# A hybrid decoder layer on eight cores: positions and forget weights load first, two heavy tiles run third by third, own rows follow, exponentials alternate with squares of raw rows

## The chip, the cores and the metric

The kernel runs on the 8 cores of one Trainium2 chip, each with its own engines: TensorE (matrix products, PE), VectorE (DVE), ScalarE (ACT), GpSimd (POOL), and SyncE (SP), which issues all loads and stores here. The cores do not talk to each other; each computes 128 of the 1024 prompt positions and one of the 8 sample sequences. The metric is the time of the slowest core in microseconds (us) on the device.

## The reference, cut to what matters

One layer of a hybrid decoder, run for a prompt of 1024 positions and for 8 samples of 8 positions, with D = 1024 and a combined projection of 13312 columns:

```python
xn = rmsnorm(x, norm_pre);  z = xn @ w_in        # columns split into q, k, v, gates ...
# A: three dilated attentions (windows 128, 512, 2048; dilation 1, 4, 16), merged by softmax
#    denominators:  p = exp(scores - lse);  o = p @ v;  out_A = sum_g softmax(lse)_g * o_g
# B: f = lb + (1 - lb) * sigmoid(bf);  S_t = diag(f_t) S_(t-1) + (1 - f_t) (x) i_t;  o_t = S_t^T q_t
#    8 heads of 128 x 128, each output normed
# C: trailing means over 2, 4, 8, 16 positions minus the token, mixed per group
merged = gate_A * (yA @ w_br_a) + gate_B * (yB @ w_br_b) + gate_C * (yC @ w_br_c)
y = x + rmsnorm(merged @ w_out, norm_post)
```

The outputs also hold new keys and values, the final states of B and the last pooling rows. All of it is float32.

## The kernel before, in words

Each core takes the 1024 positions that end with its own 128 (zeros ahead of the prompt's start), newest first, behind its 8 sample rows: 1032 columns, features on partitions, in four quarters of 258 columns (`x_raw(0..3)`). It needs all 1032 normed columns for the forget gates and the inputs of branch B, and its own 152 columns (`xg`: 16 of history, 128 own, 8 sample) for all else.

**Two kinds of products.** *Light* ones take raw float32 weights over the own columns (`light`, in weight quarters of 512 KB, two rows of 128 features each). *Heavy* ones run over all columns with weights and positions split into a high and a low half, `w_hi`/`w_lo` and parts 0 and 1 of `xc`, in three passes. ScalarE rounds the high half (`hi_upto`, `high`), VectorE or GpSimd subtracts for the low half (`lo_upto`, `x_low`); `by_vector` says which of them takes which weight quarter. The weights stream through 8 slots in the order of `stream()`; five slots hold split quarters.

**The opening (stage 1).** Every quarter of the positions passes: load, squares on ScalarE (`square`), column sums by TensorE against ones (`squares`), root on ScalarE (`root`), reciprocal and eight products with the gain on VectorE, high half on ScalarE, low half on VectorE. `x_ready` counts low halves. Before, the own rows come first: their squares, their sum, their root `rstd_o`, and the light queries `bq0` and `bq1` are computed between the quarters; then come the heavy tiles of `bf0`, the forget gates of heads 0 to 3. A heavy tile is one head: three thirds of 344 columns, in three banks of PSUM. Tile 0 ran third by third, waiting for `x_ready` 2, 3 and 4; the others have the thirds inside. Behind tile h TensorE transposes the decayed keys of head h-1 (`turn`), and behind tile 3 come the value tiles of `bi0` (`rows_of`), which wait for each quarter's low half.

**Who waits for whom there.** ScalarE's sigmoids of a tile (`gates`) free its banks; VectorE turns them into decayed keys by a scan; `keys` copies the transposed keys. GpSimd makes low halves of weights and of the own columns (`own_hl`, from `xf`), strictly in order.

**The attention part.** Positions are grouped in four classes by position modulo 4; scores of all groups stand in `prob[:, j, :]`, j = 0 to 3, and the sample's in `prob_s`. VectorE takes the maximum of a class (`most`), ScalarE the exponential with its sum, VectorE the reciprocal and the scaling (`share`); TensorE then waits for all five (`p_ready`), transposes the weights, and multiplies them with the raw rows of x (`x_r`, 4 MB, loaded in this part). The raw rows are normed through `rms_r`, a root of the sum of squares of each row: eight squares on ScalarE with sums, one for the sample, and two roots. VectorE waits for them (`rms_root`) ahead of scaling the transposes.

The order on each engine is written out by hand, one program per engine; semaphores are the only ties between them.

Of the kernel before, what the change touches and what calls it, by code (L numbers as in the profile page):

```python
# [25 lines left out]
P = 128  # L26
# [4 lines left out]
TB = 8  # L31
# [37 lines left out]
SCRATCH = 1024  # L69
SLO = 32  # L70
# [52 lines left out]
def stream():  # L123
# [8 lines left out]
    def whole(w, e):  # L132
        return [(w, 2 * q, 512 * e) for q in range(4)]

    u = [("bq0", cols(COL_BQ)), ("bq1", cols(COL_BQ + 512)),
         ("bf0", cols(COL_BF)), ("bi0", cols(COL_BI)), ("bf1", cols(COL_BF + 512)), ("bi1", cols(COL_BI + 512)),
# [20 lines left out]
def by_vector(name, q):  # L157

    return name in ("bf0", "ak0", "av0") and q % 2 == 1


def build_program(ins, outs):
# [4 lines left out]
    with ctx:  # L167
# [21 lines left out]
        ident = sb("ident", (P, P))  # L189
        ones = sb("ones", (P, P))  # L190
        eps = sb("eps", (P, 1))
        g_pre = sb("g_pre", (P, KO))
        g_post = sb("g_post", (P, KO))
        lb = sb("lower_bound", (P, BH))
        one_lb = sb("one_minus_lower_bound", (P, BH))
        h_norm = sb("h_norm", (P, 1))
        p_scale = sb("p_scale", (P, CG))
# [200 lines left out]
        def first_tile_of(pe, name, regions):  # L398


            for i, (label, out, x, ready) in enumerate(regions):
                ready(pe)
                for k in range(KO):
                    if i == 0 and k % 2 == 0:
                        wait_lo(pe, first(name) + k // 2)
                    for w, part in PASSES:
                        mm = pe.matmul(out, w_tile(w, name, k, 0), x(k)[:, part, :], start=(k == 0 and w is w_hi and part == 0),
                                       stop=(k == KO - 1 and w is w_lo))
                steps.mark(mm, label)
# [75 lines left out]
        with ExitStack() as scope:  # L485
# [3 lines left out]
            lg = sb("s1_lb", (P, BH), F32, scope)  # L489
# [20 lines left out]
            N_CONST = 6  # L510
# [22 lines left out]
            banks.go_round((0, 1), (2, 3, 4, 5, 6, 7, 2, 3))  # L533
            with nc.Block() as block:  # L534
                @block.tensor
                def _(pe):
# [11 lines left out]
                    pe.wait_ge(own_sq, 1)  # L548
                    bank = banks.take(pe, ("ssq", "own"))
                    for k in range(KO):  # L550
                        mm = pe.matmul(bank[:, 0:XO], ones[:, :], own_squares[:, k, :], start=(k == 0), stop=(k == KO - 1))
                    steps.mark(mm, ("ssq", "own"))
                    pe.wait_ge(xg_ready, 1)
                    gained = lambda k: xg[:, k, HIST:XO]
                    light_quarter(pe, "bq0", 0, gained)
                    squares(0)
                    light_quarter(pe, "bq0", 1, gained)
                    light_quarter(pe, "bq0", 2, gained)
                    squares(1)
                    light_quarter(pe, "bq0", 3, gained)  # L560
                    squares(2)
                    light_quarter(pe, "bq1", 0, gained)
                    squares(3)
                    for q in range(1, 4):
                        light_quarter(pe, "bq1", q, gained)
                    banks.go_round((4, 5, 0, 1, 6, 2, 3))
# [12 lines left out]
                    def state_sum(blk, m):  # L579
# [5 lines left out]
                        for h in range(4):  # L585
# [6 lines left out]
                    x_parts_in = [lambda pe: pe.wait_ge(x_ready, 2), lambda pe: pe.wait_ge(x_ready, 3),  # L592
                                  lambda pe: pe.wait_ge(x_ready, 4)]
                    for blk in range(2):
                        f, v = f"bf{blk}", f"bi{blk}"
                        for m in range(4):
                            h = 4 * blk + m
                            three = [banks.take(pe, ("f", h, b)) for b in range(3)]
                            if h == 0:
# [23 lines left out]
                def _(act):  # L623
                    ch = Chain(act, "act")

                    def square(c):
                        act.wait_ge(x_in[c], 16)
                        if c == 1:
                            steps.wait(act, ("ssq", "own"))
# [21 lines left out]
                    square(0)  # L651
                    root(0)
                    square(1)
                    root(1)
                    square(2)
                    high(0)
                    root(2)
# [1306 lines left out]
```

## Time and profile before

| | us |
|---|---|
| runs, median of 3 (lowest, highest) | 664.23 (661.6, 691.77) |
| the profiled execution | 665.96 |
| its span, slowest core (core 3) | 664.4 |
| spans of the eight cores | 654.4 to 664.4 |
| TensorE busy in the span | 601.1 (90%) |
| VectorE, ScalarE, GpSimd busy | 213.6, 165.6, 83.1 |
| first DMA issue; first heavy matmul | 1.06; 54.10 |

The median holds one execution of 691.77, in which some cores ran at a lower clock. The profile is of the slowest core of one execution, in microseconds from its first instruction. An engine's name stands for its busy time; "waits" tell for whom an engine stood idle; PEclk is TensorE's granted clock as a share of full, DMA share the mean busy share of 16 DMA engines. A row that tells of several instructions has their count behind an x.

### The profile page before, as it was taken

To read this page: it belongs to the slowest core of one execution; us is meant where nothing else is said; L and a number is where in the kernel's file an instruction comes from. 1 tells how busy PE (TensorE), PEld (TensorE's weight loads), DVE (VectorE), ACT (ScalarE), POOL (GpSimd) and SP (SyncE) were. 2 spreads that over 40 slices of the span, in tenths; PEclk is the share of its full clock that TensorE was granted. 3 is DMA by queue.
4 is the path that set the end of the run, shared out by engine and by line. 5 is a ranking of instruction groups with operands and counts; after the bars stand their busy time and mean duration, and the time that the engine had idled before them with its cause. 6 is when DMAs were issued, how large, how long until landed. Compare 5 with 4: busy or idle time off the path is not lost. (4 is left out here: it accounts for less than half of the span.)

```text
span 664.4 us, 11336 instructions; the slowest of 8 cores (654.4 to 664.4 us)
## 1 busy us (share of the span) xinstructions
PE 601.1 (90%) x4358; PEld 562.6 (85%) x4358; DVE 213.6 (32%) x378; ACT 165.6 (25%) x314; POOL 83.1 (13%) x41
## 2 busy tenths in 40 slices
PE   3974999999999999899996999999199999889994
PEld 3874999888999888799995999997189999889994
DVE  1489435100153200365361112242353132131214
ACT  3333314101213210020531101423762230101002
POOL 0003404010424000010010000060071400000000
PEclk9977999999999999899999899999779899989998
DMA  7974213000312100365299635676660043999910
GB/s 200 243 268 140 83 32 96 1 33 0 96 34 58 39 0 1 97 197 187 74 138 299 219 91 173 214 212 197 197 208 1 18 127 83 302 342 312 331 51 34
DMA packets 35668, 90.14 MB, mean 136 GB/s; under 512 B 5520, under 2 KB 16016, under 8 KB 35488
## 3 DMA queue, kind: packets, MB, share of 16 engines
q1 hardware_dynamic: 35616, 89.42, 44.9%
q8 instruction: 36, 0.59, 0.4%
q14 instruction: 16, 0.13, 0.1%
HBM read 86.07 MB, written 3.34 MB: 135 GB/s over the span
## 5 line engine op out<-in xcount | busy, mean ns | idle before, releaser
L386 PE MATMUL psum<-xf,w_raw 128*128 128x136 f32 (+1 forms) x896 | 110.6, 284 | 3.5 <-PEq L534 2.1
L386 PEld LDWEIGHTS psum<-xf,w_raw 128*128 128x128 f32 x896 | 107.7, 192 | 5.0 <-issue 4.6
L364 POOL TENSOR_TENSOR w_lo<-w_raw,w_hi 128x1024 fp32r<-128x1024 f32 x26 | 67.3, 2599 | 197.1 <-ACT w_hi L355 196.8
L435 PE MATMUL psum<-w_hi,xc 128*128 128x512 f32 x224 | 73.8, 401 | 0.0
L420 PE MATMUL psum<-xc,w_hi 128*128 128x344 f32 x336 | 62.2, 320 | 0.0
L420 PEld LDWEIGHTS psum<-xc,w_hi 128*128 128x128 f32 x336 | 54.4, 188 | 0.2
L435 PEld LDWEIGHTS psum<-w_hi,xc 128*128 128x128 f32 x224 | 42.1, 188 | 9.5
L435 PE MATMUL psum<-w_lo,xc 128*128 128x512 f32 x112 | 44.3, 395 | 0.0
L355 ACT ACTIVATE w_hi<-w_raw 128x1024 fp32r<-128x1024 f32 x32 | 32.9, 1056 | 37.4 <-PE psum L1371 15.3
L1228 PE MATMUL psum<-xc,a_q_keys 128*128 128x256 f32 (+1 forms) x192 | 39.4, 388 | 0.0
L420 PE MATMUL psum<-xc,w_lo 128*128 128x344 f32 x168 | 35.4, 318 | 0.0
L1228 PEld LDWEIGHTS psum<-xc,a_q_keys 128*128 128x128 f32 x192 | 33.9, 213 | 1.8
L386 PE MATMUL psum<-y_branches,w_raw 128*128 128x136 f32 x192 | 27.0, 304 | 8.1 <-DMA w_raw<-in_weights 8.1
L386 PEld LDWEIGHTS psum<-y_branches,w_raw 128*128 128x128 f32 x192 | 26.0, 212 | 9.5 <-issue 9.5
L453 DVE COPY b_area<-psum 8x512 f32<-8x512 f32 x2 | 1.4, 682 | 100.9 <-PE psum L445 100.9
L420 PEld LDWEIGHTS psum<-xc,w_lo 128*128 128x128 f32 x168 | 28.0, 188 | 0.0
L718 ACT ACTIVATE s_area<-psum 128x512 f32<-128x512 f32 x14 | 8.4, 601 | 76.8 <-PE psum L435 76.8
L1371 PE MATMUL psum<-a_x_u,w_hi 128*128 128x272 f32 x128 | 26.9, 309 | 0.0
L1575 DVE TENSOR_TENSOR a_q_keys<-psum,a_q_keys 128x512 fp32r<-128x512 f32 x16 | 11.1, 692 | 45.4 <-ACT a_q_keys L1421 45.4
L1343 PE MATMUL psum<-a_prob_t,a_x_rows 128*128 128x128 f32 x128 | 24.9, 276 | 0.4 <-ACT a_prob_t_sample L1464 0.4
L435 PEld LDWEIGHTS psum<-w_lo,xc 128*128 128x128 f32 x112 | 21.1, 189 | 4.4
L1345 PE MATMUL psum<-a_prob_t,a_x_rows 128*128 128x128 f32 x128 | 24.7, 275 | 0.0
(264 smaller groups left out, 935.2 us busy)
## 6 DMA issues: line engine op xcount, KB each, us to landing
w_raw<-in_weights SPq DMA_DIRECT2D x112, 512.0 KB, 6.9
w_raw_more<-in_weights SPq DMA_DIRECT2D x24, 512.0 KB, 15.6
s_area<-in_x_c SPq DMA_DIRECT2D x4, 1032.0 KB, 13.6
a_x_rows<-in_x_r SPq DMA_DIRECT2D x4, 1024.0 KB, 14.9
a_v_cached<-in_v_cached SPq DMA_DIRECT2D x1, 1280.0 KB, 8.2
a_k_cached<-in_k_cached SPq DMA_DIRECT2D x2, 512.0 KB, 10.6
a_mask<-in_mask_core SPq DMA_DIRECT2D x1, 720.0 KB, 11.4
y_branches<-in_x_o SPq DMA_DIRECT2D x1, 608.0 KB, 4.7
```

Of the source, the lines that this page charges most:

```text
L355: act.activation(w_hi[:, s % NQ, :, :], raw_of(n), ACT.Copy).then_inc(hi_ready, 1)
L364: eng.tensor_tensor(w_lo[:, s, :, :], raw_of(n), w_hi[:, s, :, :].bitcast(F32), ALU.subtract).then_inc(lo_ready[who], 1)
L386: mm = pe.matmul(light_banks[name, m][:, 0:x(k).shape[-1]], raw_of(n)[:, k % 2, m * P:(m + 1) * P], x(k), start=(k == 0), stop=(k == 2 * n ...
L420: mm = pe.matmul(out, w_tile(w, name, k, m), x(k)[:, part, :], start=(k == 0 and w is w_hi and part == 0 and not shared), stop=(k == KO - ...
L435: mm = pe.matmul(out, x(k)[:, part, :], w_row(w, name, k), start=(k == 0 and w is w_hi and part == 0), stop=(k == KO - 1 and part == 1))
L453: ch.link(dve.tensor_copy(dst, bank[SLO:SLO + TB, :]))
L718: banks.free(act.activation(dst, bank[:, :], ACT.Copy), ("v", blk, m))
L1228: mm = pe.matmul(out, q2[(k + KO * (2 - g)) % Q2][:, w, j * P:(j + 1) * P], xc[:, k, part, c:c + CLS * n - CLS + 1:CLS], start=(k == 0 and ...
L1343: pe.matmul(out[:, :, j, :], x_r[:, 2 * j, k * P:(k + 1) * P], pt[g][:, 0, j * P:(j + 1) * P], start=True, stop=False)
L1345: mm = pe.matmul(out[:, :, j, :], x_r[:, 2 * j + 1, k * P:(k + 1) * P], pt[g][:, 1, j * P:(j + 1) * P], start=False, stop=True)
L1371: mm = pe.matmul(own[m][:, 0:2 * NEW].rearrange("p (a n) -> p a n", a=2), w_tile(w, u, k, m), xu[:, k, part, 0:m + 2:m + 1, :], start=(k = ...
L1575: banks.free(dve.tensor_tensor(q2[i % Q2][:, 1, :].rearrange(form, j=CLS, h=AH), bank.rearrange("p (h j i) -> p h j i", h=AH, j=CLS), q2[i ...
```

## The change

Four things change.

1. **What loads first.** The positions now lie in memory quarter by quarter, so one quarter is 128 rows of 8256 bytes; before, it was 1024 rows of 1032 bytes. Six small constants are packed into one list, `packed`, of which 29 columns load behind the first quarter and the identity later. The order is quarter 0, list, quarter 1, two quarters of `bf0`, quarter 2, two of `bf0`, quarter 3, and then the own rows.
2. **Two heavy tiles third by third.** `opening` runs each third of tiles 0 and 1 of `bf0` as soon as its positions are split. Only then come the own sum, `bq0`, the turn of head 0, and `bq1`. The four low halves of `bf0` are all VectorE's.
3. **Own rows follow.** The own root stands behind the sigmoids of head 1, the own split behind the keys of head 1. The round of PSUM banks changes.
4. **Exponentials and squares.** Each exponential of a class is followed by two squares of raw rows; the sample's square and the two roots come last. Of the near values' weights (`av0`) VectorE takes quarters 0 and 1 instead of 1 and 3.

```diff
-    return name in ("bf0", "ak0", "av0") and q % 2 == 1
+    return name == "bf0" or name == "ak0" and q % 2 == 1 or (name, q) in (("av0", 0), ("av0", 1))
...
+                    for c in range(4):
+                        squares(c)
+                    banks.go_round((0, 1, 2, 3, 4, 5, 6))
+
+                    def opening():
+
+                        three = {m: [banks.take(pe, ("f", m, b)) for b in range(3)] for m in range(2)}
+                        for b in range(3):
+                            pe.wait_ge(x_ready, b + 2)
+                            for m in range(2):
+                                part_of_tile(pe, "bf0", m, (("f", m, b), three[m][b][:, 0:THIRD],
+                                                            x_cols(b * THIRD, (b + 1) * THIRD)))
+                        pe.wait_ge(own_sq, 1)
+                        bank = banks.take(pe, ("ssq", "own"), LONG)
...
+                        pe.wait_ge(xg_ready, 1)
+                        gained = lambda k: xg[:, k, HIST:XO]
+                        light(pe, "bq0", gained)
+                        turn(0)
+                        light(pe, "bq1", gained)
...
                     for blk in range(2):
                         f, v = f"bf{blk}", f"bi{blk}"
                         for m in range(4):
-                            hi_upto(act, last(f) + (0, 1, 1, 4)[m])
+                            hi_upto(act, first(v) + ((0, 0, 1, 4), (0, 1, 1, 4))[blk][m])
                             gates(4 * blk + m)
+                            if (blk, m) == (0, 1):
+                                own_parts()
                             if m > 0:
                                 keys(4 * blk + m - 1)
+                            if (blk, m) == (0, 2):
+                                own_split()
...
+                    for c in range(4):
+                        sp.dma_start(x_raw(c), A["x_c"][c, :, :, :]).then_inc(x_in[c], 16)
+                        if c == 0:
+                            sp.dma_start(packed[:, 0:SMALL], A["packed"][:, 0:SMALL]).then_inc(g_in, 16)
+                        load_upto(sp, (0, 2, 4, 4)[c])
                     sp.dma_start(xg, A["x_o"]).then_inc(own_in, 16)
...
                 for j in range(CLS + 1):
                     act.wait_ge(max_ready, j + 1)
                     x = prob[:, j, :] if j < CLS else prob_s[:, :]
                     act.activation(x, x, ACT.Exp, bias=mx[:, j:j + 1], scale=SCALE, accum_out=den[:, j:j + 1])\
                         .then_inc(exp_ready, 1)
+                    if j == 0:
+                        for q in range(4):
+                            act.wait_ge(x_r_in[q], 16)
+                    if j < CLS:
+                        row_squares(2 * j)
+                        row_squares(2 * j + 1)
```

`part_of_tile` is the old first tile's inner loop for one third; `own_parts` takes the own root, `own_split` waits for `xf` and makes the own high halves and the sample's. In the first block of heads, the first weight quarter of `bi0` is rounded one tile later than before.

**The order on VectorE in the opening.** Before, from quarter 1's low half on (`xc` is a low half of positions, `s_area` the products with the gain, `s_rstd` the reciprocal), without the eight rows of `bq0` that stand behind the first of these:

```order
L531 TENSOR_TENSOR xc<-s_area,xc 128x8x258
...
L781 RECIPROCAL s_rstd<-s_rstd 128x258
L783 SCALAR_TENSOR_TENSOR s_area<-s_area,g_pre,s_rstd 128x258 x8
L531 TENSOR_TENSOR xc<-s_area,xc 128x8x258
L781 RECIPROCAL s_rstd<-s_rstd 128x258
L783 SCALAR_TENSOR_TENSOR s_area<-s_area,g_pre,s_rstd 128x258 x8
L531 TENSOR_TENSOR xc<-s_area,xc 128x8x258 x2
L364 TENSOR_TENSOR w_lo<-w_raw,w_hi 128x1024 x2
```

Now, from VectorE's third instruction on:

```order
L363 TENSOR_TENSOR w_lo<-w_raw,w_hi 128x1024 x2
L783 RECIPROCAL s_rstd<-s_rstd 128x258
L788 SCALAR_TENSOR_TENSOR s_area<-s_area,packed,s_rstd 128x258 x8
L783 RECIPROCAL s_rstd<-s_rstd 128x258
L788 SCALAR_TENSOR_TENSOR s_area<-s_area,packed,s_rstd 128x258 x8
L528 TENSOR_TENSOR xc<-s_area,xc 128x8x258 x2
L363 TENSOR_TENSOR w_lo<-w_raw,w_hi 128x1024 x2
L783 RECIPROCAL s_rstd<-s_rstd 128x258
L788 SCALAR_TENSOR_TENSOR s_area<-s_area,packed,s_rstd 128x258 x8
L783 RECIPROCAL s_rstd<-s_rstd 128x258
L528 TENSOR_TENSOR xc<-s_area,xc 128x8x258
L788 SCALAR_TENSOR_TENSOR s_area<-s_area,packed,s_rstd 128x258 x8
```

The low weight halves moved from the end of the chain to two places inside it, and there are four instead of two.

**The order on ScalarE around the own rows.** Before, right ahead of the sigmoids of head 0 (`x_own_hi_lo` is the own high half, `s_lb_exp` an exponential for the lower bound):

```order
L643 ACTIVATE xc<-s_area 128x8x258
L355 ACTIVATE w_hi<-w_raw 128x1024 x2
L667 ACTIVATE x_own_hi_lo<-xf 128x8x128
L668 ACTIVATE x_sample<-xf 128x8x32
L672 ACTIVATE s_lb_exp<-s_lb 128x8
```

Now, from the own root on (`s_rstd_own`; the L693 to L700 rows are the sigmoids of head 2, the L685 rows the keys of heads 0 and 1):

```order
L665 ACTIVATE s_rstd_own<-psum,eps 128x152
L685 ACTIVATE s_area<-psum 128x4x128
L685 ACTIVATE s_area<-psum 128x3x128
L354 ACTIVATE w_hi<-w_raw 128x1024
L693 ACTIVATE b_area<-psum 128x8
L695 ACTIVATE b_area<-psum 128x128
L700 ACTIVATE s_area<-psum 128x208
L700 ACTIVATE s_area<-psum 128x344 x2
L685 ACTIVATE s_area<-psum 128x4x128
L685 ACTIVATE s_area<-psum 128x3x128
L672 ACTIVATE x_own_hi_lo<-xf 128x8x128
L673 ACTIVATE x_sample<-xf 128x8x32
```

The own high half moved from ahead of all sigmoids to behind those of head 2 and the keys of head 1, and the own root stands between sigmoids.

**The order on ScalarE in the attention part.** Before, behind the last weight quarter of the near values:

```order
L1444 ACTIVATE y_branches,a_rows_rms<-a_x_rows 128x1024 x8
L1445 ACTIVATE y_branches,a_rows_rms_sample<-a_x_rows_sample 8x1024
L1446 ACTIVATE a_rows_rms<-a_rows_rms,eps 128x8
L1447 ACTIVATE a_rows_rms_sample<-a_rows_rms_sample,eps 8x1
L1451 ACTIVATE a_prob,a_sum<-a_prob,a_max 128x672 x4
L1451 ACTIVATE a_prob_sample,a_sum<-a_prob_sample,a_max 128x664
```

Now:

```order
L1472 ACTIVATE a_prob,a_sum<-a_prob,a_max 128x672
L1467 ACTIVATE y_branches,a_rows_rms<-a_x_rows 128x1024 x2
L1472 ACTIVATE a_prob,a_sum<-a_prob,a_max 128x672
L1467 ACTIVATE y_branches,a_rows_rms<-a_x_rows 128x1024 x2
L1472 ACTIVATE a_prob,a_sum<-a_prob,a_max 128x672
L1467 ACTIVATE y_branches,a_rows_rms<-a_x_rows 128x1024 x2
L1472 ACTIVATE a_prob,a_sum<-a_prob,a_max 128x672
L1467 ACTIVATE y_branches,a_rows_rms<-a_x_rows 128x1024 x2
L1472 ACTIVATE a_prob_sample,a_sum<-a_prob_sample,a_max 128x664
L1481 ACTIVATE y_branches,a_rows_rms_sample<-a_x_rows_sample 8x1024
L1482 ACTIVATE a_rows_rms<-a_rows_rms,eps 128x8
L1483 ACTIVATE a_rows_rms_sample<-a_rows_rms_sample,eps 8x1
```

Four of the five exponentials moved ahead of squares; the roots moved behind the last exponential.

## Rows read from the trace of the kernel before

**Rows 1.** Waits of TensorE, whole span: total us, times, longest us.

```profile
PE psum L1317 <- DVE a_prob_sample L1630: 14.5, 1, 14.5
PE psum L407 <- DVE w_lo L364: 8.8, 1, 8.8
```

**Rows 2.** Windows: us, PE, PEld, DVE, ACT, POOL busy (instructions), PEclk, DMA share, GB/s.

```profile
0.00:30.00 30.00, 18.60 (x96) 16.86 (x96) 7.79 (x13) 7.62 (x8) 0.20 (x4) 0.94 0.85 217
...
364.00:366.00 2.00, 1.94 (x20) 1.59 (x21) 0.43 (x1) 0.00 (x0) 0.00 (x0) 0.50 0.98 352
```

**Rows 3.** DMA view of 565 to 600 us, in which weights are loaded.

```profile
DMA packets 3246, 11.34 MB, mean 324 GB/s; under 512 B 360, under 2 KB 360, under 8 KB 3243
```

**Rows 4.** Groups by line, ScalarE, 0 to 66 us: busy us, mean ns.

```profile
L632 ACT ACTIVATE b_area<-s_area 128x2064 f32<-128x2064 f32 x4 | 7.7, 1920 | 2.8 <-DMA s_area<-in_x_c 2.8
...
L643 ACT ACTIVATE xc<-s_area 128x2064 fp32r<-128x2064 f32 x4 | 7.7, 1918 | 3.8 <-DVEq L787 3.8
...
L355 ACT ACTIVATE w_hi<-w_raw 128x1024 fp32r<-128x1024 f32 x4 | 4.0, 1044 | 0.0
...
L638 ACT ACTIVATE s_rstd<-psum,eps 128x258 f32<-128x258 f32 x4 | 1.9, 479 | 20.8 <-PE psum L543 20.8
```

**Rows 5.** Order of time, VectorE, 20 to 40 us: start us, us, what.

```profile
22.54 1.77 DVE L781 RECIPROCAL s_rstd<-s_rstd 128x258 f32<-128x258 f32 x1 [9.48 <-ACT s_rstd L638]
...
24.42 3.27 DVE L783 SCALAR_TENSOR_TENSOR s_area<-s_area,g_pre,s_rstd 128x258 f32<-128x258 f32 x8
...
35.67 2.31 DVE L531 TENSOR_TENSOR xc<-s_area,xc 128x2064 fp32r<-128x2064 f32 x1 [0.27 <-DVE s_area L783]
```

**Rows 6.** Tile w_raw, 0 to 70 us: duration ns min/median/max, first and last start.

```profile
L364 DVE TENSOR_TENSOR w_lo<-w_raw,w_hi x2: 1212/2287/3362, 60.5 to 63.8; 128x1024 fp32r<-128x1024 f32 x2
```

**Rows 7.** Order of time, TensorE, 0 to 135 us.

```profile
18.21 3.65 PE L543 MATMUL psum<-b_area,ones 128*128 128x258 f32 x16
...
22.16 3.94 PE L386 MATMUL psum<-y_branches,w_raw 128*128 128x136 f32 x32 [0.29 <-DMA w_raw<-in_weights]
...
76.78 1.12 PE L420 MATMUL psum<-xc,w_hi 128*128 128x344 f32 x6
...
88.11 0.93 PE L575 MATMUL psum<-ident,s_area 128*128 128x128 f32 x7
88.79 1.19 PE L420 MATMUL psum<-xc,w_hi 128*128 128x344 f32 x6
...
112.92 0.47 PE L435 MATMUL psum<-w_hi,xc 128*128 128x512 f32 x1
...
118.59 0.93 PE L575 MATMUL psum<-ident,s_area 128*128 128x128 f32 x7
```

**Rows 8.** Order of time, ScalarE, 75 to 430 us.

```profile
101.25 1.03 ACT L679 ACTIVATE s_area<-psum 128x512 f32<-128x512 f32 x2
...
283.31 1.28 ACT L958 ACT_TABLE_LOAD   x1 [14.93 <-PE psum L386]
...
329.26 1.10 ACT L987 ACTIVATE b_k<-b_area 128x1088 f32<-128x1088 f32 x1
```

**Rows 9.** Order of time, GpSimd, 65 to 260 us.

```profile
69.22 2.40 POOL L733 TENSOR_TENSOR x_own_hi_lo<-xf,x_own_hi_lo 128x1024 fp32r<-128x1024 f32 x1 [6.40 <-ACT x_sample L668]
...
71.84 0.95 POOL L737 MEMSET b_area<- 128x1024 f32 x1
78.59 4.09 POOL L364 TENSOR_TENSOR w_lo<-w_raw,w_hi 128x1024 fp32r<-128x1024 f32 x1 [5.80 <-ACT w_hi L355]
```

**Rows 10.** Order of time, ScalarE and TensorE in the attention part.

```profile
461.15 1.06 ACT L1444 ACTIVATE y_branches<-a_x_rows 128x1024 f32<-128x1024 f32 x1 [8.55 <-DMA a_x_rows<-in_x_r]
...
471.10 1.06 ACT L1445 ACTIVATE y_branches<-a_x_rows_sample 8x1024 f32<-8x1024 f32 x1
...
474.15 0.86 ACT L1451 ACTIVATE a_prob<-a_prob,a_max 128x672 f32<-128x672 f32 x1
...
481.62 1.10 ACT L1455 ACTIVATE a_x_u<-xf 128x1088 fp32r<-128x1088 f32 x1
...
489.88 0.46 PE L1343 MATMUL psum<-a_prob_t,a_x_rows 128*128 128x128 f32 x2 [0.40 <-ACT a_prob_t_sample L1464]
```

More of the change, by code:

```diff
@@ L69 @@
 SCRATCH = 1024
+SMALL = 3 * KO + CG + 1
 SLO = 32
@@ L396, in build_program, with part_of_tile @@
         started = set()
[L398 to L409, printed above, removed]
+        def part_of_tile(pe, name, m, region):
+            label, out, x = region
+            for k in range(KO):
+                if m == 0 and k % 2 == 0:
+                    wait_lo(pe, first(name) + k // 2)
+                for w, part in PASSES:
+                    mm = pe.matmul(out, w_tile(w, name, k, m), x(k)[:, part, :], start=(k == 0 and w is w_hi and part == 0),
+                                   stop=(k == KO - 1 and w is w_lo))
+            steps.mark(mm, label)
         def tile_of(pe, name, m, regions, end=False):
@@ L545, in squares @@
                         steps.mark(mm, ("ssq", c))
[L548 to L566, printed above, removed]
+                    for c in range(4):
[10 more added lines that the diff above has]
+                        bank = banks.take(pe, ("ssq", "own"), LONG)
+                        for k in range(KO):
+                            mm = pe.matmul(bank[:, 0:XO], ones[:, :], own_squares[:, k, :], start=(k == 0), stop=(k == KO - 1))
+                        steps.mark(mm, ("ssq", "own"))
+                        pe.wait_ge(xg_ready, 1)
[3 more added lines that the diff above has]
+                        light(pe, "bq1", gained)
                     def turn(h):
@@ L646, in _ @@
                     act.activation(rstd[0][:, 0:1], eps[:, :], ACT.Square)
+                    square(0)
+                    square(1)
+                    hi_upto(act, first("bf0") + 2)
+                    root(0)
+                    square(2)
+                    root(1)
+                    square(3)
+                    high(0)
+                    hi_upto(act, first("bf0") + 3)
+                    high(1)
+                    hi_upto(act, last("bf0"))
+                    root(2)
+                    high(2)
@@ L647, in _ @@
+                    root(3)
+                    high(3)
                     act.wait_ge(own_in, 16)
+                    steps.wait(act, ("ssq", 3))
                     act.activation(own_squares, xg, ACT.Square).then_inc(own_sq, 1)
-                    bank = banks.read(act, ("ssq", "own"))
-                    banks.free(act.activation(rstd_o[:, :], bank[:, 0:XO], ACT.Sqrt, bias=eps[:, :], scale=1.0 / D), ("ssq", "own"))
-                    square(0)
-                    root(0)
-                    square(1)
```

139 lines of the change are left out of this document (64 added, 75 removed).

## The prediction

> **What bounds the kernel now.** I read the waits of TensorE first. TensorE is busy for 90% of the span, so only the places where it waits can give time back. Two waits stand out [rows 1]: 14.5 us ahead of the transposes of the attention weights, and 8.8 us ahead of the first heavy tile. All other waits of its list are shorter, and those of the opening belong to the same stretch as the second. The clock comes next: after a wait of 4.6 us the granted clock is 0.50 of full (1.2 instead of 2.4 GHz) in the stretch behind it [rows 2], so a wait costs more than its length. Where one new wait of several us arises I charge 2 us more for the slow restart, an estimate: four to five us at half speed lose about half of that.
>
> The change touches both waits. I work each out on the old kernel's own scale of time, as if all ahead of it stood still.
>
> **The opening: when do the positions land?** The last quarter of the positions is now behind 4 x 1032 KB of positions and 4 x 512 KB of weights, 6.3 MB. The old opening moved 217 GB/s over its first 30 us [rows 2]; at that pace the last quarter lands at 29.2 us. Later loads of 4 KB rows run at 324 GB/s [rows 3]; 6.3 MB take 19.5 us, and with 2.5 us until the first bytes flow (an estimate; the first issue stands at 1.06 us) that is 22. The positions' rows grow from 1 KB to 8 KB, so they become like the weights: I take 23.5, near the quick end, and keep 22 and 29.2. The Trainium skill (DMA: Bandwidth & Descriptors, Specifications) gives 512 bytes as enough for line rate; by that the longer rows bring nothing, and the landing would stay at the 29.2 of the old pace. That is the first rival below.
>
> **The chain from there.** ScalarE squares the last quarter (1.9 us), then makes the high half of quarter 0 (1.9), rounds a weight quarter (1.0) and makes the high half of quarter 1 (1.9) [rows 4]; VectorE makes its low half (2.3) [rows 5]. 23.5 + 9.0 and 0.4 of handing over: the first third is ready at 32.9. Then VectorE in its new order: two low weight halves of 1.2 us [rows 6], a reciprocal (1.8) and the eight products of quarter 2 (3.3, and 0.3 of waiting for them) [rows 5]: 40.7. ScalarE: high half 1.9, root 0.5 [rows 4]: 43.1. VectorE: reciprocal 1.8, low half of quarter 2, 2.3 [rows 5]: 47.2. This releases the second third. Quarter 3 needs 3.6 + 1.9 + 2.3 more and is there at 55.0, before the second third has been computed.
>
> From 47.2 TensorE has no wait that I can find. A heavy tile takes 11.3 us (76.78 to 88.11) [rows 7], so two thirds of two tiles are 15.1; 2.0 for the slow restart, since it has waited since about 42.7; the sum of own squares 2.2 (16 passes of 152 columns, scaled from 3.65 us for 16 of 258); four times 3.94 for the 128 passes of the two light queries' tiles, 15.8; seven transposes 0.7 [rows 7]. Tile 2 begins at 83.0, and I add 0.6 for handing over: 83.6. Before, it began at 88.8 [rows 7]. **Gain 5.2.** The first third, the four column sums and the loads of the light weights lie beside this chain; if VectorE were late with a low weight half, that cover would go, at 1.2 us each.
>
> **What the move makes late.** Own rows now follow. Their high half stands on ScalarE behind the sigmoids of tile 2 and the key copies of tile 1. Tile 2 ends 11.3 us after it began. There the sigmoids need their table again, because the own root has been put between sigmoids: a table load of 1.28 us, which in this kernel starts only after the wait ahead of it [rows 8]. Sigmoids and key copies end 2.2 us after the tile (102.28 less 100.12) [rows 8]; the two own copies are about 1.5. So GpSimd starts 16.3 us after tile 2's begin; it needs 3.6 for the own low half, the sample's and the clearing (69.22 to 72.79) and then four low weight halves, 2.4 each undisturbed and 4.1 where VectorE runs a long operation beside it [rows 9]. The last is ready at 29.7 undisturbed and at 33.1 with two disturbed. TensorE begins the first value tile 24.0 after tile 2's begin, takes 1.4 us a quarter (112.92 to 118.59), and so wants the last at 28.3 [rows 7]. Before, GpSimd had done the own half during tile 0. **Cost 1.4 to 4.8; I take 3.2,** since VectorE's scan falls beside part of it. Behind the value tiles are only state sums with slack. The Trainium skill (ScalarE: Activation LUTs, What ACT_TABLE_LOAD costs) charges about 2.7 us for each switch of a set, the load and a drain. By it the sum would be 1.4 worse here and 1.4 worse below. The trace does not bear out the drain: the first exponential and the first sigmoids start as the 1.28 us end.
>
> **The attention part.** The exponentials waited behind eight squares of raw rows and a sample's. Now the first exponential runs while the rows are still landing, and the squares start with their landing, which the change does not move: 461.15 [rows 10]. Eight squares take 9.95 us (461.15 to 471.10); four exponentials about 0.95 each with their sums read out, 3.8: the last one ends at 474.9, instead of 481.6 [rows 10]. Transposes could start 6.7 us earlier. But ScalarE must also do the sample's square 1.2, a table load 1.28 for the roots and the roots 0.5, now behind the exponentials: 477.9. From the end of the exponentials to the products with raw rows it was 8.26 us (481.62 to 489.88), of which 0.4 was waiting; ScalarE is what they wait for there [rows 10], with four weight roundings of 1.0 us each [rows 4] ahead of its copies. So the products start at 477.9 + 7.8 = 485.7: 4.2 earlier, not 6.7. TensorE, done with the transposes some 3 us before, restarts slowly: 1.8. **Gain 2.4;** bounds none and 6.7. The exchange of the four low halves of the near values between VectorE and GpSimd costs nothing: the 14.5 us wait behind them covers it.
>
> The small constants packed into one list shorten SP's issue; this is in the landing time.
>
> **Sum:** -5.2 + 3.2 - 2.4 = -4.4. The profiled execution took 665.96 us (span 664.4), 1.7 above the median of the runs, 664.23. From the median: **about 660 us.**
>
> **Rivals.**
> 1. *The positions land late.* If the longer rows are no quicker, landing at 29.2 instead of 23.5 makes the opening 0.5 us slower instead of 5.2 faster, and with the 3.2 of the low halves and the gain of 2.4 the kernel takes 665.5. It turns slower than before once the last quarter lands later than 27.9. For it: the old pace. Against it: that pace held small lists and 1 KB rows, while the DMA engines were 85% busy. Chance 0.18.
> 2. *No late low halves.* GpSimd runs undisturbed (1.4 instead of 3.2), neither restart is slow (2.0 and 1.8 saved): 654.4. For it: VectorE's scan could fall between GpSimd's operations. Against it: low clock stands behind every long wait I looked at. Chance 0.2.
> 3. *Each switch between exponential and square loads a table.* Eight more loads of 1.28 us, 10.2, put the products at 495.9, 6.0 later than before, and the sum at +4.0: 668. The Trainium skill (ScalarE: Activation LUTs, Table sets: the hidden batching unit) says to batch by set, not to alternate, which speaks against this order. Here a square runs behind a sigmoid with no load of its own [rows 8], so squares go with more than one set. Chance 0.05.
>
> **Numbers.** The forecast has 0.55, its own range 656 to 664; 0.02 is for what I have not seen. The range to hold 8 in 10 takes in most of rivals 1 and 2: 651 to 667. 2% of 664.23 is 13.3 us, about what a measurement here can tell from no change. Faster than 651 needs rival 2 together with the quick landing and the whole 6.7: 0.08. Slower than 677.5 needs rival 3 on top of rival 1: 0.02. The rest, 0.90, is within 2%.
>
> **What would show it.** Right: the last quarter's square near 23.5 us; tile 2's first matmul near 83.6; waits of TensorE on GpSimd's low halves in the first value tile, about 3 us in all; one table load ahead of the third sigmoids; the wait ahead of the transposes about 7.5 us long, and a new one of about 3 us on ScalarE's copy ahead of the products. Wrong: a square of positions after 28 us, table loads among the exponentials, or the value tile without a wait.

## The result, and the profile after

| | before | changed |
|---|---|---|
| median of the runs, us (lowest to highest) | 677.65 (659.87 to 691.77), 7 runs | 660.91 (656.28 to 672.49), 7 runs |
| ratio of the undisturbed runs | 1 | 0.9941, 95% interval 0.9912 to 0.997 |
| the profiled execution, us | 665.96 | 656.28 |
| spans of its cores, us | 654.4 to 664.4 | 645.6 to 654.8 |

Four of the seven executions before, three of the seven changed ones and, for reasons that are open, all eight of the changed kernel in one later session (1 of 11 of the kernel before there) hold neighbouring cores that ran 10 us or more longer at a lower granted clock, mostly near 0.92: the ratios leave such executions out, the two medians above hold them. The ratio is worth 3.9 us, where -4.4 was forecast. That the median of 660.91 lies beside the 660.0 of the forecast is luck, since its set and that of the kernel before hold such executions in different numbers. The sum came out near the ratio. Its two parts did not: the attention part brought more than was forecast, and the opening lost where a gain was forecast. The experiments below show both.

First the waits of TensorE in the changed kernel, on the core that the prediction was worked out on (total us, times, longest):

```profile
core 3 of [0, 1, 2, 3, 4, 5, 6, 7], span 651.7 us
PE psum L540 <- ACT b_area L628: 14.7, 3, 10.5
PE psum L1341 <- DVE a_prob_sample L1661: 9.7, 1, 9.7
PE psum L405 <- DVE xc L528: 8.1, 2, 4.8
...
PE psum L575 <- DVE s_area L845: 1.6, 1, 1.6
PE psum L1341 <- ACT a_v L1489: 1.4, 1, 1.4
PE psum L433 <- POOL w_lo L363: 1.1, 1, 1.1
PE psum L418 <- ACT s_area L700: 1.0, 1, 1.0
```

The first row is the column sums, which wait for the squares of the positions as these land. The 14.5 us ahead of the transposes of the attention weights [rows 1] are 9.7 (6.2 to 11.1 over the cores). The 8.8 us ahead of the first heavy tile [rows 1] have become 8.1 on the thirds. Four more waits are new: 1.1 us on GpSimd's low halves, 1.6 on VectorE's keys, 1.0 ahead of tile 3 on banks that the sigmoids free (L418), and 1.4 for a bank in the middle of the transposes (L1341 on the copies of the near values, L1489).

The opening in the order of time, same core (start us, us, what; in brackets the idle time before and what ended it), ScalarE, then TensorE, VectorE and GpSimd:

```profile
26.33 1.92 ACT L628 ACTIVATE b_area<-s_area 128x2064 f32<-128x2064 f32 x1 [4.63 <-DMA s_area<-in_x_c]
...
95.70 1.28 ACT L693 ACT_TABLE_LOAD   x1 [16.80 <-PE psum L418]
...
35.50 0.55 PE L405 MATMUL psum<-xc,w_hi 128*128 128x344 f32 x2 [3.27 <-DVE xc L528]
...
49.68 0.63 PE L405 MATMUL psum<-xc,w_hi 128*128 128x344 f32 x1 [4.83 <-DVE xc L528]
...
84.37 1.20 PE L418 MATMUL psum<-xc,w_hi 128*128 128x344 f32 x6
...
97.72 1.18 PE L418 MATMUL psum<-xc,w_hi 128*128 128x344 f32 x6 [1.03 <-ACT s_area L700]
...
115.49 0.47 PE L433 MATMUL psum<-w_hi,xc 128*128 128x512 f32 x1 [1.07 <-POOL w_lo L363]
...
118.68 0.96 PE L575 MATMUL psum<-packed,s_area 128*128 128x128 f32 x7 [1.57 <-DVE s_area L845]
...
99.30 2.02 DVE L843 TENSOR_TENSOR_SCAN s_area<-s_area,eps 128x896 f32<-128x896 f32 x1
...
110.50 2.62 DVE L842 TENSOR_SCALAR s_area<-s_area,one_minus_lower_bound,lower_bound 128x896 f32<-128x896 f32 x1 [4.86 <-ACT s_area L700]
113.22 4.01 DVE L843 TENSOR_TENSOR_SCAN s_area<-s_area,eps 128x896 f32<-128x896 f32 x1
...
105.51 9.84 POOL L363 TENSOR_TENSOR w_lo<-w_raw,w_hi 128x1024 fp32r<-128x1024 f32 x4
```

The last quarter's square starts at 26.33 (25.2 on the mean of the cores), the first third at 35.50, the second at 49.68, tile 2 at 84.37. But the transposes behind the first value tile start at 118.68, where they stood at 118.59 [rows 7]: all that was gained is lost between 84 and 118 us. The last three rows show a part of it that the prediction did not have. VectorE's scaling and scan, beside GpSimd's four low halves, take 2.62 and 4.01 us; one tile earlier the same two take 0.75 and 2.02. GpSimd hardly pays: its four take 9.84, 2.46 each where 2.40 is the time alone. Its last ends at 115.35 and the scan at 117.23, about the scan's own time later, so these rows fit a scan that stood until GpSimd had done.

One core is not enough here. These are means over the eight cores of a profiled execution, each read from that core's order of time:

| us | tile 2 begins | transposes behind the first value tile | first square of raw rows to the products with them |
|---|---|---|---|
| before | 86.3 | 116.1 | 28.1 |
| changed | 83.3 | 117.6 | 23.8 |
| changed, another session | 83.2 | 117.6 | 23.8 |

### The profile page after: what moved, and what is told of

The parts are those of the page before. It is cut to its first block and busy times, and to the rows that moved or that the text cites. A ratio compares the mean times of both kernels' runs of the same rounds, so it can differ in the third digit from the quotient of the medians.

```text
span 654.8 us, 11341 instructions; the slowest of 8 cores (645.6 to 654.8 us)
## 1 busy us (share of the span) xinstructions
PE 594.8 (91%) x4358; PEld 555.6 (85%) x4358; DVE 211.7 (32%) x380; ACT 167.2 (26%) x316; POOL 76.5 (12%) x39
## 5 line engine op out<-in xcount | busy, mean ns | idle before, releaser
L385 PE MATMUL psum<-xf,w_raw 128*128 128x136 f32 (+1 forms) x896 | 108.7, 281 | 3.3 <-PEq L531 2.1
L385 PEld LDWEIGHTS psum<-xf,w_raw 128*128 128x128 f32 x896 | 106.0, 190 | 4.6 <-issue 4.2
L363 POOL TENSOR_TENSOR w_lo<-w_raw,w_hi 128x1024 fp32r<-128x1024 f32 x24 | 59.3, 2486 | 114.6 <-ACT w_hi L354 114.5
L418 PE MATMUL psum<-xc,w_hi 128*128 128x344 f32 x288 | 53.4, 320 | 1.0 <-ACT s_area L700 1.0
L418 PEld LDWEIGHTS psum<-xc,w_hi 128*128 128x128 f32 x288 | 46.6, 188 | 1.4 <-issue 1.2
L405 PE MATMUL psum<-xc,w_hi 128*128 128x344 f32 x96 | 24.5, 341 | 9.6 <-DVE xc L528 9.6
L418 PE MATMUL psum<-xc,w_lo 128*128 128x344 f32 x144 | 30.3, 318 | 0.0
L540 PE MATMUL psum<-b_area,ones 128*128 128x258 f32 x64 | 17.0, 428 | 14.1 <-ACT b_area L628 14.1
L540 PEld LDWEIGHTS psum<-b_area,ones 128*128 128x128 f32 x64 | 13.6, 216 | 17.2 <-issue 14.9
L405 PEld LDWEIGHTS psum<-xc,w_hi 128*128 128x128 f32 x96 | 17.9, 204 | 10.2 <-issue 10.2
L1367 PE MATMUL psum<-a_prob_t,a_x_rows 128*128 128x128 f32 x128 | 24.9, 276 | 0.8 <-ACT a_prob_t_sample L1495 0.8
L1606 DVE TENSOR_TENSOR a_q_keys<-psum,a_q_keys 128x512 fp32r<-128x512 f32 x16 | 11.1, 692 | 43.3 <-ACT a_q_keys L1445 43.1
```

Of the source, the lines that this page charges most:

```text
L363: eng.tensor_tensor(w_lo[:, s, :, :], raw_of(n), w_hi[:, s, :, :].bitcast(F32), ALU.subtract).then_inc(lo_ready[who], 1)
L385: mm = pe.matmul(light_banks[name, m][:, 0:x(k).shape[-1]], raw_of(n)[:, k % 2, m * P:(m + 1) * P], x(k), start=(k == 0), stop=(k == 2 * n ...
L405: mm = pe.matmul(out, w_tile(w, name, k, m), x(k)[:, part, :], start=(k == 0 and w is w_hi and part == 0), stop=(k == KO - 1 and w is w_lo))
L418: mm = pe.matmul(out, w_tile(w, name, k, m), x(k)[:, part, :], start=(k == 0 and w is w_hi and part == 0 and not shared), stop=(k == KO - ...
L540: mm = pe.matmul(bank[:, 0:CHUNK], ones[:, :], x_squares(c)[:, k, :], start=(k == 0), stop=(k == KO - 1))
L1367: pe.matmul(out[:, :, j, :], x_r[:, 2 * j, k * P:(k + 1) * P], pt[g][:, 0, j * P:(j + 1) * P], start=True, stop=False)
```

## The experiments

Each ratio is to the kernel before, timed in the same session, with its 95% interval.

**Theory.** The attention part is the whole gain, since the slow restart that was charged to it does not arise. The opening loses, since its gain is 3 us on the mean and the late low halves cost 4.5. **Rivals:** the two parts as forecast (-2.0 and -2.4); the gain comes with the new order of loads; the landing does not depend on the length of rows.

### The two halves alone

`attn_only`: the kernel before with point 4 of the change alone: squares between the exponentials, as below, the sample's square and the roots behind both, and the exchange of the near values' low halves.

```diff
+                    if j < CLS:
+                        row_squares(2 * j)
+                        row_squares(2 * j + 1)
```

> The kernel before with only the attention part changed (the exponentials between the squares of the raw rows, the roots behind both, the near values' low halves exchanged). Theory after seeing the result: the attention part is the gain. Mean of the 8 cores: from the first square of raw rows to the products with raw rows 23.8 us instead of 28.1, the opening as before (turn of the third tile's successor, the transposes behind the first value tile, at 116.1), ratio 0.993 to 0.995. The prediction as written: 2.4 us of gain, ratio 0.9964. Rival: the gain of the whole change comes from the opening and the loads behind it, and this half alone gives 0.999 or more, because later loads hold TensorE up again.

Measured: 0.9936 (0.9913 to 0.9959); 23.8 us from the squares to the products, transposes behind the first value tile at 115.4.

`open_only`: the rest of the change, without that piece.

> The changed kernel with its attention part put back as before. Theory after seeing the result: averaged over the cores the opening alone gains nothing; the transposes behind the first value tile start at 117.6 (116.1 before), ratio 1.000 to 1.003. The prediction as written: gain 2.0 us, ratio 0.997. Rival: the 4 us that the changed kernel gained between 117 and 457 us belong to the new order of loads at the start; then this half alone gives 0.994 to 0.997 although its first 120 us are no shorter.

Measured: 1.0068 (1.0044 to 1.0093); tile 2 at 84.7, the transposes at 119.6. The theory held in sign and was too small in size: here the opening alone makes the kernel slower. The size goes with the clock of the session. The windows of core 3 (us, busy time of PE, PEld, DVE, ACT, POOL, then PEclk, DMA share, GB/s) show it, first in this run:

```profile
68.00:76.00 8.00, 8.00 (x71) 8.00 (x70) 2.68 (x10) 1.67 (x2) 0.00 (x0) 0.99 0.52 147
76.00:88.00 12.00, 12.00 (x84) 12.00 (x83) 6.97 (x14) 1.92 (x3) 0.00 (x0) 0.81 0.79 224
```

TensorE is busy without a break from 52 us on, the granted clock has been back at 1.00 since 56, and it falls to 0.81 for 12 us all the same. In this stretch the three profiled kernels with the new opening that were timed together (`open_only`, `short_rows`, `split_early`) had 0.81 to 0.95 on their cores, and `attn_only`, timed with them and with the old opening, 1.00 on all eight; what in the opening matters for it is open. The same kernel was run in another session (the record has chip number 8 for both, so a difference between chips is not shown):

> The changed kernel's opening alone, once more on another chip. Theory: of the 4.5 us that it lost in the first of these runs, some 2 came from a granted clock of 0.81 between 76 and 90 us, 30 us behind the wait for the second third; where the chip grants 1.00 there, tile 2 begins at 83.5, the transposes behind the first value tile start at 117.6 to 118.3, and the ratio is 1.002 to 1.004. Rival (the loss is in the order of work, whatever the clock): 1.0065 again.

```profile
68.00:76.00 8.00, 8.00 (x72) 8.00 (x71) 2.50 (x9) 1.67 (x2) 0.00 (x0) 1.00 0.41 135
76.00:88.00 12.00, 12.00 (x96) 12.00 (x95) 7.17 (x15) 1.92 (x3) 0.00 (x0) 1.00 0.85 261
```

Measured: 1.0023 (0.9996 to 1.0049), tile 2 at 83.4, the transposes at 117.8: as the theory had it. This interval holds 1, so only the first session shows the opening alone as slower. Beside it, in the same session, the whole change:

> The changed kernel, a third time, beside its opening alone. Theory: what it gains over the opening alone is the attention part's 0.64%, so 0.996 to 0.998 where the opening alone gives 1.003, and 1.000 where it gives 1.0065. Rival: the whole is better than its parts (0.994 with an opening that loses).

Measured: 0.9946 (0.9922 to 0.9971). The halves, 1.0023 and 0.9936, give 0.996 together, and the interval holds both that and the 0.994 of the rival, so a whole that is better than its parts is not excluded. The first ratio has come again.

A run before that was inconclusive:

> The changed kernel once more, on the chip of the runs that divide it. Theory: its two halves add up, 0.9936 for the attention part and 1.0068 for the opening give 1.000 (0.998 to 1.003); the 0.9941 of the first comparison was helped by a granted clock of 0.96 to 0.97 in its fast runs, which leaves the products behind the opening's waits undisturbed. Rival: the halves help each other (the attention's gain needs the earlier loads) and 0.994 comes again.

Measured: 1.0123 (1.0096 to 1.0151), but some cores of each of its runs had a mean clock near 0.92 (0.923 beside 0.970 in the profiled one), so this ratio speaks for neither theory. On the cores at 0.956 and above the 23.8 us from squares to products were as in the table.

### The length of the rows

`short_rows`: the changed kernel with the positions' list of before.

```diff
-                        sp.dma_start(x_raw(c), A["x_c"][c, :, :, :]).then_inc(x_in[c], 16)
+                        sp.dma_start(x_raw(c), A["x_c"][:, :, c * CHUNK:(c + 1) * CHUNK]).then_inc(x_in[c], 16)
```

> The changed kernel with the positions' list as before: 1032-byte rows instead of 8256, same order of loads and of work. The prediction: longer rows bring the last quarter's landing forward from about 29 to 23.5; so here its square starts at 28 to 30 us instead of 25.3 and tile 2 begins 3 to 5 us later (86 to 88 us), ratio to the kernel before 0.6% above that of the changed kernel. Rival (rows of 1 KB are no slower): square at 25.3, tile 2 at 83.5, same time as the changed kernel.

Measured: the last quarter's square at 28.9 to 34.6 (mean 31.5, where 25.2 stood), tile 2 at 90.6, ratio 1.0046 (1.0028 to 1.0064). Rival 1 falls. Windows of core 3, the changed kernel and then this run:

```profile
2.00:14.00 12.00, 3.50 (x8) 2.86 (x9) 0.00 (x0) 4.25 (x4) 0.00 (x0) 1.00 0.92 273
```

```profile
2.00:14.00 12.00, 1.02 (x3) 0.86 (x4) 0.00 (x0) 2.97 (x3) 0.00 (x0) 1.00 0.91 220
```

With the DMA engines equally busy on this core (0.92, 0.91), the loads of this stretch, positions and some weights, move 273 GB/s with positions in 8 KB rows and 220 with 1 KB rows; over the cores it is 263 to 292 (busy 0.91 to 0.97) and 214 to 228 (0.83 to 0.91). The Trainium skill (DMA: Bandwidth & Descriptors, Specifications) gives 512 bytes as enough for line rate; the trace does not agree. Tile 2 was 6 us later than in `open_only`, but the time rose by only 0.4%, some 3 us (1.0046 against an estimate of 1.0004, the product of the two halves timed beside it). Where the other 3 us went is not shown: at the first square of raw rows the profiles are still 5.7 us apart (466.7 and 461.1 on the mean).

### The late low halves

`split_early`: ScalarE makes the high halves of the own rows in its idle time.

```diff
-                            if (blk, m) == (0, 2):
-                                own_split()
+                            if (blk, m) == (0, 1):
+                                own_split()
```

> The changed kernel with one thing moved: ScalarE makes the high halves of the own rows and the sample's right after tile 0's key copies, where it is idle from 78 to 94.8 us, instead of behind tile 2's sigmoids. Theory (the late low halves cost about 4.4 us, through GpSimd and through VectorE working beside it): GpSimd starts the own low half at about 87 instead of 99.6 us; the waits of 1.1 us on its low halves and of 1.6 us on VectorE's difference go, VectorE's scaling and scan are back at 0.75 and 2.0 us; from tile 2's begin to the transposes behind the first value tile 31.5 us instead of 34.3 (29.8 before; the table load ahead of the sigmoids stays); ratio about 0.4% below that of the changed kernel. Rival (something else, as the clock, sets this stretch): still 33.5 or more and the same time. The prediction's 3.2 lies between them: 31.1 with the table load gone, 32 with it.

Measured: 0.9956 (0.994 to 0.9973) beside 1.0004 for the halves of the same session; from tile 2 to the transposes 31.8 us, 0.7 of it tile 2 itself at a lower clock (12.1 for 11.4). GpSimd on core 3:

```profile
89.23 2.38 POOL L743 TENSOR_TENSOR x_own_hi_lo<-xf,x_own_hi_lo 128x1024 fp32r<-128x1024 f32 x1 [88.54 <-ACT x_sample L673]
```

It starts 11 us earlier and takes 2.38 instead of 2.99 in the changed kernel. Of the three waits between tile 2 and the transposes one is left, 1.0 us at tile 3 behind the sigmoids and their table load. Then that load was moved too, and the last two low halves of the first weights given to GpSimd, which idles there (`open_best`, whose activation is a sigmoid of no use but to load the table):

```diff
+                                act.activation(rstd[0][:, 0:1], eps[:, :], ACT.Sigmoid)
...
-    return name == "bf0" or name == "ak0" and q % 2 == 1 or (name, q) in (("av0", 0), ("av0", 1))
+    return name == "bf0" and q < 2 or name == "ak0" and q % 2 == 1 or (name, q) in (("av0", 0), ("av0", 1))
```

> The changed kernel with its opening mended in three places: the own rows split early (as in the run before), the sigmoids' table loaded in ScalarE's idle time ahead of tile 2's end, and the low halves of the last two quarters of the first weights on GpSimd, idle there, instead of VectorE. Theory (VectorE's chain sets the second third, the table load stands ahead of the sigmoids): second third released 2.4 us earlier (46 instead of 48.5), tile 2 at 82.2 instead of 84.6, from there to the transposes behind the first value tile 30.5 instead of 31.8; ratio 0.5% below the run with the early split, 0.991. Rival (GpSimd beside VectorE slows both): second third as before or later, ratio 0.994 to 0.996.

Measured: 0.9891 (0.9848 to 0.9935). One of the five executions in this ratio, 667.08 us, had two cores at 0.925; the other four (657.64 to 658.88) stand at 0.987 of the kernel before. From tile 2 to the transposes 29.8 us, as before the change; the transposes start at 112.5. The two mends part the loss cleanly (means of the cores, us):

| | transposes behind tile 2 to those behind tile 3 | from there to those behind the first value tile |
|---|---|---|
| before | 12.1 | 6.4 |
| changed | 13.3 | 9.6 |
| `split_early` | 13.3 | 6.4 |
| `open_best` | 12.1 | 6.3 |

So 3.2 us are the late own split and 1.3 the table load ahead of the sigmoids, which holds up the banks of tile 3. On core 3, GpSimd and TensorE in the order of time, and a window:

```profile
29.71 7.94 POOL L363 TENSOR_TENSOR w_lo<-w_raw,w_hi 128x1024 fp32r<-128x1024 f32 x2 [29.02 <-ACT w_hi L354]
...
47.82 0.40 PE L405 MATMUL psum<-xc,w_hi 128*128 128x344 f32 x1 [2.78 <-DVE xc L528]
```

```profile
48.00:56.00 8.00, 8.00 (x51) 7.80 (x51) 5.76 (x9) 3.04 (x2) 0.00 (x0) 1.00 0.00 0
```

GpSimd takes 4.0 us for each low half beside VectorE (1.2 there), and still the second third starts 1.9 us earlier than in the changed kernel; but 1.5 of these are a landing that came earlier on this core (24.87 for 26.33). The wait ahead of it is 2.78 instead of 4.83, and the clock from 48 to 56 us is 1.00 instead of 0.64. On the mean of the cores it is 57.1 us from the last quarter's square to tile 2, where `changed_again` in the same session has 58.1: a gain of 1.0.

### What the products with raw rows wait for

`exps_first`: all five exponentials, then the eight squares.

> The changed kernel with all five exponentials ahead of the squares of raw rows. Theory (ScalarE's sequence ahead of its copies is what the products wait for): the transposes start right behind the last value rows, 9 to 10 us earlier, yet the products with raw rows only 1 to 2 us: squares 10, sample's 1.2, table load 1.3, roots 0.5, then 8.6 us of copies and weight roundings still stand ahead; ratio 0.2% below the changed kernel. Rival (the exponentials are the limit, as the 6.7 us of the prediction's upper bound took it): products 6 us earlier or more, ratio 0.8% below.

Measured: 1.0122 (1.0101 to 1.0144), with cores near 0.92 in each of the four runs as in `changed_again`, so only the attention part is read, on core 5 (mean clock 0.969). TensorE in the order of time:

```profile
465.12 1.03 PE L1341 MATMUL psum<-packed,a_prob 128*128 128x128 f32 x8
478.34 3.65 PE L1341 MATMUL psum<-packed,a_prob 128*128 128x128 f32 x16 [12.19 <-ACT a_v L1487]
```

The transposes start 0.2 us behind the last value rows and stop after eight, for 12.2 us: two banks are held by the near values, which ScalarE copies only behind its roots. VectorE needs 1.8 us from one maximum to the next, so the last exponential starts 7 us behind the first, and the squares, which now wait for it, start 7.9 us behind the first (0.9 to 5.7 in the changed kernel). From the start of the last value product to the products with raw rows: 19.1 us, against 17.9 in the changed kernel in that session on the cores at 0.956 and above. The rival falls, and the theory's 1 to 2 us were not there either.

`copies_moved`: the exponentials as in the change, but the near values are copied by VectorE and the weight roundings follow the copies of the transposes.

```diff
+                for b in range(2):
+                    bank = banks.read(dve, ("av", 0, b))
+                    banks.free(dve.tensor_copy(v0[b][:, :], bank), ("av", 0, b))
```

> The changed kernel with its exponentials where they are, but ScalarE's list behind the roots cut: the two copies of near values go to VectorE (idle there), the copy of the new rows and the four weight roundings behind the copies of the transposes. Theory (two limits in a row): the transposes start as before, 13.5 us behind the first square plus 1.3, and take 7.7 us; the wait of 1.4 us in them goes, products start 1 to 2 us earlier, ratio 0.2% below the changed kernel. Rival (ScalarE's list alone is the limit): products 4 us earlier, ratio 0.6% below.

Measured on an execution with all cores at 0.965 and above: 21.4 us from the squares to the products instead of 23.8, nearer to the theory; the wait of 1.4 us is gone. It has no ratio.

Both ideas together, with squares only between the last exponentials, when the rows have landed, and the mended opening (`all_mended`); then the same attention part behind the old opening (`old_open_mended`):

> The mended opening (run before) together with a mended attention part: near values copied by VectorE, the copy of new rows and the four weight roundings behind the copies of the transposes, and three exponentials, square, exponential, square, exponential, then six squares. Theory (three limits stand one behind the other: the landing of the raw rows, ScalarE's list, the bank that the transposes wait for): transposes start 0.3 us behind the last value rows, products with raw rows 11 to 12 us behind them (21.4 in the kernel before, 17 in the changed one); with the opening 4 us shorter than before the ratio is 0.98. Rival: VectorE and ScalarE meet elsewhere and products come 15 us or more behind the value rows; ratio 0.987 to 0.99.

> The kernel before with the same mended attention part and its old opening. Theory (the two parts add up): about 0.5% above the run with both mended, 0.985. Rival (the opening's order of loads is worth something behind 120 us too): 0.99 or more.

Measured: **0.9822 (0.9792 to 0.9852)** and 0.9891 (0.9862 to 0.992); products 18.9 us behind the first square in both. The 0.7% between them is the mended opening: at the transposes behind the first value tile it is 4.1 us ahead (111.7 and 115.8 on the mean), 0.6%. The rival's 0.99 lies in the second interval, so more than that from the new order of loads is not excluded. `all_mended` beats both kernels; its undisturbed runs took 649.66 to 652.05 us, those of the kernel before 660.82 to 665.15. Its transposes on core 0:

```profile
458.45 1.94 PE L1342 MATMUL psum<-packed,a_prob 128*128 128x128 f32 x16 [0.39 <-DVE a_prob_sample L1660]
461.03 1.06 PE L1342 MATMUL psum<-packed,a_prob 128*128 128x128 f32 x8 [0.64 <-DVE a_v_sample L1680]
469.83 1.09 PE L1348 MATMUL psum<-packed,a_prob_sample 128*128 128x128 f32 x4 [7.73 <-DVE a_prob_t L1693]
...
471.75 0.77 PE L1368 MATMUL psum<-a_prob_t,a_x_rows 128*128 128x128 f32 x2
```

The 14.5 us ahead of the transposes are 0.39. What is left stands in their middle: 7.73 us for banks that VectorE empties only when the roots are there, so the products come 13.7 us behind the value rows and not 11 to 12.

## Why the prediction was right or wrong

**Right in kind: the landing and the chain behind it, with two misses that cancel.** The landing came 1.7 late, 25.2 on the mean (26.3 on core 3) for 23.5. From there to the first third it is 9.2 us on core 3 for 9.4, to the second third 23.4 for 23.7, and from the second third to tile 2 34.7 for 36.4, 1.0 of this because the two light queries took 14.8 and not 15.8. So tile 2 began at 83.3 on the mean, where 83.6 was forecast, partly by luck. Rival 1's mechanism is refuted by `short_rows`. Rival 3 is refuted by the trace: no table load stands among the exponentials and squares, one (1.28 us) ahead of the roots. Rival 2 had the restart of the attention part right, and GpSimd almost undisturbed, but the late low halves cost their 3.2 us all the same, through VectorE, and the second third did restart slowly (0.64 from 48 to 56 us).

**Wrong: the gain of 5.2 us at tile 2.** The failed step is its base, "before, it began at 88.8". That was core 3, nearly the latest of eight; over the cores tile 2 began at 82.7 to 88.8, 86.3 on the mean, and the last quarter's square at 34.4 to 39.0. The new opening begins tile 2 at 82.3 to 84.6. On core 3 the gain was 4.4, on the mean 3.0.

**Wrong: 3.2 us for what the move makes late.** It cost 4.5: 29.8 us from tile 2 to the transposes became 34.3. The bounds (1.4 to 4.8) held it. The late split cost just 3.2, but by luck, since its form was another: the wait on GpSimd is 1.1, not 3, and the rest is VectorE's keys, whose scaling and scan took 3.9 us longer beside GpSimd (a wait of 1.6). I had counted what VectorE does to GpSimd and not what GpSimd does to VectorE. The other 1.3 are the banks of tile 3, which the sigmoids freed late behind their table load: I had that load only on GpSimd's path, and TensorE's own wait for it at nothing. `split_early` took the 3.2 away, `open_best` all. (The terms that I wrote for GpSimd's last low half add up to 29.5 and 32.9, not 29.7 and 33.1.)

**Wrong: 1.8 us for a slow restart in the attention part.** The products did start 4.3 us earlier (28.1 to 23.8; forecast 4.2). The restart cost nothing more than before, for the old kernel had the same one. Windows of core 3, before and after (columns as above):

```profile
470.00:482.00 12.00, 0.00 (x0) 0.00 (x0) 5.68 (x15) 8.86 (x18) 0.00 (x0) 0.57 0.44 155
482.00:488.00 6.00, 5.09 (x24) 4.87 (x25) 5.05 (x11) 5.96 (x8) 5.14 (x3) 0.50 0.29 89
488.00:500.00 12.00, 11.60 (x100) 11.29 (x99) 3.91 (x10) 4.75 (x8) 6.62 (x3) 0.96 0.78 243
```

```profile
470.00:482.00 12.00, 8.43 (x42) 7.18 (x43) 6.16 (x17) 10.63 (x17) 7.32 (x4) 0.56 0.47 145
482.00:488.00 6.00, 6.00 (x56) 6.00 (x56) 2.16 (x3) 2.07 (x3) 4.44 (x2) 1.00 0.94 313
```

In both, the transposes run at 0.50 and the products at 1.00: the transposes take the slow stretch. This term measured 0, so the part is worth 4.3 us and not 2.4 (0.9936). The wait of 3 us on ScalarE's copy that I expected ahead of the products was 0.3 on this core and at most 1.2: slow transposes filled most of it, and 1.4 us of waiting stood in their middle.

**So the sum was right by errors that cancel:** -3.0 + 4.5 - 4.3 = -2.8 where -5.2 + 3.2 - 2.4 = -4.4 stood. The profiles have 4.0 us more gain between 117 and 457 us, and 2.5 behind the products, which was not taken apart. About half of the 4.0 goes with the clock and not with the change: a granted clock of 0.93 from 300 to 350 us costs about 3.5 us (an estimate, 0.07 of 50), and it stood so on six cores before and on two of the changed kernel, 1.8 us on the mean. The rest goes with TensorE's waits there, 9.0 us before and 6.3 after on the mean: 1.8 less for loads, which `old_open_mended` with the old opening does not wait for either, and 0.8 for a low half of the near weights. That wait is gone in each run with the exchange between VectorE and GpSimd, and the prediction had put the exchange at nothing; whether it reaches the end is not shown. For the clock, `open_only_2` and `changed_3` have the same work up to the near weights; these are core 2 of each:

```profile
300.00:350.00 50.00, 49.42 (x457) 47.30 (x456) 24.02 (x36) 16.23 (x50) 3.15 (x2) 0.93 0.60 133
```

```profile
300.00:350.00 50.00, 49.30 (x462) 47.22 (x461) 24.76 (x43) 16.23 (x50) 3.15 (x2) 1.00 0.63 156
```

It stood so on seven cores of the one and three of the other. What sets it is open.

## What to carry to other kernels

Work a change out on the mean of the cores, or on every core, when loads set the time of a stretch: one core's early numbers were 2.5 us off here. Charge a slow restart only where the old kernel has none at that place. When work moves onto an idle engine, price it on both engines that then run side by side. And when one wait shrinks less than its cause, look for the next limit in the row: here rows landing, ScalarE's list and two banks stood one behind the other, and moving the exponentials alone lost 1.2 us of the stretch (`exps_first`), while a change to all three took the part from 0.6% to 1.1%.

## What the hardware showed that was not expected

- VectorE's scan of 896 columns takes 2.02 us alone and 4.01 beside GpSimd's low halves, its scaling 0.75 and 2.62. GpSimd's low half takes 2.4 alone, 4.09 in the kernel before, where VectorE's scan had begun first (78.46 and 78.59), and 2.46 in the changed one, where GpSimd had. So here the engine that came second paid; no run was made for this alone.
- With the positions in 8 KB rows the first loads came in at 263 to 292 GB/s, in 1 KB rows at 214 to 228.
- The granted clock fell to 0.81 for 12 us in the middle of unbroken work (76 to 88 us) in one session and stayed at 1.00 there in another, same kernel; in the first session the kernel with the old opening had 1.00 there.
- A table load of 1.28 us cost TensorE 1.3 us ahead of tile 3; one dummy sigmoid in ScalarE's idle time took all of it away.
